# A decoder layer on eight cores: the load of the cached values moves from SyncE's queue to GpSimd's

## The chip, the cores and the metric

The kernel runs on all 8 cores of one Trainium2 chip, the same program on each, with no exchange between them. The metric is the device time in microseconds of the slowest core. A core has TensorE (PE), VectorE (DVE), ScalarE (ACT), GpSimd (POOL or Pool) and SyncE (SP), which here only issues DMAs; 16 DMA engines per core move the data, fed by one hardware queue from SP and one software queue from Pool.

## The reference

One inference step of one decoder layer, for 512 prompt tokens and for 8 sample sequences of 4 tokens each. Each core takes 64 prompt tokens and one sample sequence, so 68 rows, and reads all weights. What matters here is the cross attention; for the sample the keys and values come from a cache:

```python
def _cross_attn(h, k, v, w_q, w_o):
    Bn, L, _ = h.shape
    q = (h @ w_q).reshape(Bn, L, N_XHEADS, XHEAD_DIM)
    s = jnp.einsum('blhd,bmhd->bhlm', q, k).astype(jnp.float32) / math.sqrt(XHEAD_DIM)
    p = jax.nn.softmax(s, axis=-1).astype(h.dtype)
    o = jnp.einsum('bhlm,bmhd->blhd', p, v).reshape(Bn, L, D_MODEL)
    return o @ w_o

    mk, mv = _mem_kv(mem_prompt, norm_mem[l], w_k[l], w_v[l])
    xp, npool, nconv = _layer(xp, mk, mv, zp, zc, 0, *lw)                # prompt
    xs, spool, sconv = _layer(xs, cache_mem_k[l], cache_mem_v[l], ...)   # sample: cached keys and values
    # in _layer: mixing sub-layer, then cross attention, then squared-ReLU MLP, each added to x
```

## The kernel before

All weights are streamed once, in 240 units of 128 x 2048 float32 (1024 KB) each, numbered 0 to 239 in the order of the stages (`STAGES`): mix 0 to 31, out 32 to 47, two slices 48 to 51, q 52 to 67, k 68 to 81, v 82 to 95, o 96 to 111, up 112 to 175, down 176 to 239. A unit goes through four engines: SP loads it into a buffer (`raw`), ACT copies it to a rounded copy (`cut` in the ACT block, the line 697 of the profile, `high<-raw`), DVE subtracts that from it (`low`, line 737), and PE multiplies both parts with the tokens (line 1091). PE then counts `units_used` up.

There are 8 buffers (`RING`), and from unit 96 on four more. `slots()` works out which load goes into which buffer and which unit held it before; SP waits until that unit is used; the profile puts this wait down to the line of the load that it holds, 509 (`weights`) or 511 (`own`, the core's own order of columns). In the k and v stages load n takes the buffer of unit n - 8, so load 89 needs unit 81, load 92 unit 84, load 93 unit 85; loads 95 to 97 need unit 87; loads 98 to 103 need units 88 to 93, as 96 and 97 go into the first two of the additional buffers.

SP's loads are one list in program order: a wait ahead of one load holds all behind it. Four other loads are put into that list at fixed places (`OTHER_LOADS`, line 123): the memory rows, a small map, the cached keys and the cached values. The cached values (2048 KB) come ahead of load 89 (`LAST["k", 7] + LAG["cache_v"]` is 81 + 8). Their tile `CACHE_V` lies in the room of the turned memory rows, `mem_turned_high`, which the scores read; so SP first waits for `scored` to reach 4, which is when PE has done the last of four groups of scores. By the lists of work behind each unit (`AFTER`) that group comes after unit 84. The reader of the cached values is `sample_out`, line 1195, after unit 92.

Pool only issues small DMAs: three loads at the start, five stores of rows (`rows_stored`), the two stores of keys and values (`kv_out`, at about 200 us), and then it waits for these stores to land.

Of the kernel before, what the change touches and what calls it, by code (L numbers as in the profile page):

```python
# [77 lines left out]
def plan():  # L78

    first, last, units = {}, {}, 0  # L80
    for stage, blocks, whole in STAGES:
        for b in range(blocks):
            count = whole - 1 if stage == "k" and key_block(b)[0] == 0 else whole // 2 if (stage, b) == ("v", 0) else whole
            first[stage, b], last[stage, b] = units, units + count - 1
            units += count
    return first, last, units


FIRST, LAST, SPLITS = plan()
# [7 lines left out]
def own_rows(b):  # L97
# [5 lines left out]
    if stage == "k":  # L103
# [9 lines left out]

LAG = {
    "split_slice": 3, "turn_v": 2,
    "mem": 0, "w_pool": 1, "cache_k": 4, "cache_v": 8, "extra_0": 0, "extra_1": 8, "fold": 2,
    "pool_diff": 1, "pool_map": 3, "conv": 0, "gate": 1, "turn_mem": 3, "sample_scores": 2,
    "fold_k": 1, "split_k": 1, "scores": 3, "softmax": 0, "probs": 1,
    "turn_probs_0": 4, "turn_probs_1": 4, "mem_mix": 1, "fold_v": 1, "sample_out": 1, "sample_turn": 2}
ACT_LAG = {"conv": 4, "fold_out": 1}  # L120
DVE_LAG = {"conv": 4, "fold_out": 1, "probs": 1, "pool_diff": 3}

OTHER_LOADS = {FIRST["mix", 1] + LAG["mem"]: "mem", FIRST["mix", 1] + LAG["w_pool"]: "w_pool", FIRST["q", 0] + LAG["cache_k"]: "cache_k",
               LAST["k", 7] + LAG["cache_v"]: "cache_v"}
assert len(OTHER_LOADS) == 4

EXTRA = 2
EXTRA_FROM = [(FIRST["o", 0] + LAG["extra_0"], LAST["v", 1]), (FIRST["o", 0] + LAG["extra_1"], LAST["v", 3])]
# [23 lines left out]
def copies_through(b):  # L152
    return sum(COPIES[x] for x in BLOCKS[:BLOCKS.index(b) + 1])
# [148 lines left out]
def build(nc, weights, mem, w_pool, own, cache_k, cache_v, x_t, params, band, state_pool, state_conv,  # L302
          y_t, kv_out, pool_prompt, conv_prompt, pool_sample, conv_sample):
    ctx = ExitStack()
    with ctx:
# [7 lines left out]
        def at(name, shape, dtype, offset):  # L313
            return nc.alloc_sbuf_tensor_at(name, shape, dtype, offset=offset)
# [36 lines left out]
        CACHE_V = at("cached_values", [P, MT, D], F32, mem_at + MT * D * 4)  # L351
# [49 lines left out]
        def sem(name):  # L401
            return ctx.enter_context(nc.semaphore(name))

        raw_loaded = [sem(f"raw_loaded_{s}") for s in range(RING + EXTRA * len(EXTRA_FROM))]
        mem_loaded, w_pool_loaded, cache_k_loaded, cache_v_loaded = (sem(f"{n}_loaded") for n in ("mem", "w_pool", "cache_k", "cache_v"))
# [14 lines left out]
        scored, sample_scored, sample_cleared = sem("scored"), sem("sample_scored"), sem("sample_cleared")  # L420
# [11 lines left out]
        def raw(n):  # L432
            slot = SLOTS[n][0]
            return RAW[:, slot, :] if slot < RING else MORE_RAW[(slot - RING) // EXTRA][:, (slot - RING) % EXTRA, :]
# [38 lines left out]
        def piece(p):  # L473
            return slice(PK * p, PK * p + PK)
# [4 lines left out]
        with nc.Block() as block:  # L479

            @block.sync
            def _(sp):
                for p in range(PIECES):
                    sp.dma_start(X[:, piece(p), :], x_t[:, piece(p), :]).then_inc(x_loaded[p], 16)
                sp.dma_start(PAR[:, :], params).then_inc(par_loaded, 16)
                for n in range(SPLITS):
                    other = OTHER_LOADS.get(n)
                    if other == "mem":
                        sp.dma_start(MEMR[:, :, :], mem).then_inc(mem_loaded, 16)
                    elif other == "w_pool":  # L490
                        sp.dma_start(W_POOL[:, :], w_pool).then_inc(w_pool_loaded, 16)
                    elif other == "cache_k":

                        sp.wait_ge(rows_stored, 16 * 5)
                        sp.wait_ge(units_used, LAST["mix", 3] + 1)
                        sp.dma_start(CACHE_K[:, :, :], cache_k).then_inc(cache_k_loaded, 16)
                    elif other == "cache_v":

                        sp.wait_ge(scored, 4)
                        sp.dma_start(CACHE_V[:, :, :], cache_v).then_inc(cache_v_loaded, 16)  # L500
                    slot, _, before = SLOTS[n]
                    if before is not None:

                        sp.wait_ge(units_used, before + 1)
                    elif slot >= RING:

                        sp.wait_ge(units_used, EXTRA_FROM[(slot - RING) // EXTRA][1] + 1)
                    if n in SHARED_SPLITS:
                        sp.dma_start(raw(n), weights[SHARED_SPLITS.index(n)]).then_inc(raw_loaded[slot], 16)
                    elif len(OWN_ROWS[n]) == 1:  # L510
                        sp.dma_start(raw(n), own[OWN_ROWS[n][0]]).then_inc(raw_loaded[slot], 16)
                    else:

                        to = raw(n).rearrange("p (e k n) -> p e k n", e=2, n=SLICE)
                        cols = slice(0, SLICE) if n <= LAST["v_slice", 0] else slice(SLICE, 2 * SLICE)
                        for e, row in enumerate(OWN_ROWS[n]):
                            sp.dma_start(to[:, e, :, :], own[row].rearrange("p (k n) -> p k n", n=HD)[:, :, cols]).then_inc(raw_loaded[slot], 16)
                for p in range(PIECES):

                    sp.wait_ge(normal, PIECES * FINAL + p + 1)  # L520
                    sp.dma_start(y_t[:, piece(p), :], XG[:, piece(p), 0:T]).then_inc(y_stored, 16)
                sp.wait_ge(y_stored, 16 * PIECES)

            @block.gpsimd
            def _(pool):
                pool.dma_start(U[TH:UROWS, :], state_pool).then_inc(state_loaded, 16)
                pool.dma_start(Z[TZ:ZROWS, :], state_conv).then_inc(state_loaded, 16)
                pool.dma_start(BAND[0:UROWS, :, :], band).then_inc(state_loaded, 16)
                pool.wait_ge(state_loaded, 48)

                pool.wait_ge(copied, copies_through(("mix", 0)))
                pool.dma_start(pool_prompt, U[OWN - KEEP:OWN, :]).then_inc(rows_stored, 16)
                pool.dma_start(pool_sample[0:KEEP - DEC, :], U[TH + DEC:UROWS, :]).then_inc(rows_stored, 16)
                pool.dma_start(pool_sample[KEEP - DEC:KEEP, :], U[OWN:T, :]).then_inc(rows_stored, 16)
                pool.wait_ge(z_made, 2)
                pool.dma_start(conv_prompt, Z[OWN - TAPS + 1:OWN, :]).then_inc(rows_stored, 16)
                pool.dma_start(conv_sample, Z[T - TAPS + 1:T, :]).then_inc(rows_stored, 16)
                for n in (1, 0):

                    pool.wait_ge(kv_copied, 2 - n)  # L540
                    pool.dma_start(kv_out[n], KV[n][:, :, :]).then_inc(kv_stored, 16)
                pool.wait_ge(rows_stored, 16 * 5)
                pool.wait_ge(kv_stored, 32)

# [809 lines left out]
```

## Time and profile before

| | us |
|---|---|
| median of 3 runs | 852.2 (850.55, 852.2, 869.3) |
| the profiled execution | 849.0 |
| its span on the slowest core, core 7 | 847.2 |
| spans of the other cores | 833.6 to 843.8 |

| engine | busy us | share of the span |
|---|---|---|
| PE | 762.3 | 90% |
| DVE | 660.7 | 78% |
| ACT | 562.9 | 66% |
| POOL | 5.6 | 1% |

The profile is that of core 7. Times count from the start of its span. PE, DVE and ACT are busy when an instruction executes; SPq is the queue of SP, whose waits and issues are listed apart. DMA share is the mean busy share of the core's 16 DMA engines, GB/s what they moved. A chain of waits is followed back from the last instruction, at each step to what released it; a DMA in it is counted from its issue to its landing, time in the queue included.

### The profile page before, as it was taken

The page shows a single profiled execution, that of the slowest core. Times are in us where ns is not written, and L with a number is a line of the kernel's source. Part 1 is how long each engine was busy: PE and PEld are TensorE (multiplying, and loading weights), DVE is VectorE, ACT ScalarE, POOL GpSimd, SP SyncE. Part 2 cuts the span into 40 slices and gives each one's busy share as a digit, 9 for nine tenths or more (in the row PEclk, how much of TensorE's full clock was granted, in tenths as well). Part 3 has the DMA queues.
Part 4 walks back from the last instruction along what each step waited for, and adds up shares of the span by engine and source line. Part 5 has one row for each costly group of instructions (what it writes and reads, how often), then busy time and mean ns, then how long its engine had stood idle before and what let it go on. Part 6 is the DMA issues. An engine that isn't in the chain of part 4 may idle for free.

```text
span 847.2 us, 9307 instructions; the slowest of 8 cores (833.6 to 847.2 us)
## 1 busy us (share of the span) xinstructions
PE 762.3 (90%) x3562; PEld 474.1 (56%) x3562; DVE 660.7 (78%) x741; ACT 562.9 (66%) x697; POOL 5.6 (1%) x14
## 2 busy tenths in 40 slices
PE   3859999999996978799979999999999999999994
PEld 2536666687644767675645666555555454554442
DVE  6648898987776967579887988887888677787774
ACT  5465767856766665667766777776777666666662
POOL 0000000000000000000000000000000000000000
PEclk9979999999998989989979999999999999999997
DMA  8999999999999851899999999999999999999982
GB/s 262 328 332 331 334 336 333 329 315 347 319 340 330 260 202 50 257 337 331 341 336 334 332 338 337 335 339 326 342 340 337 335 331 339 341 335 335 331 280 27
DMA packets 42092, 261.91 MB, mean 309 GB/s; under 512 B 6385, under 2 KB 11121, under 8 KB 11328
## 3 DMA queue, kind: packets, MB, share of 16 engines
q1 hardware_dynamic: 41616, 260.48, 92.9%
q0 software_dynamic: 432, 0.84, 0.4%
q8 instruction: 28, 0.46, 0.2%
q14 instruction: 16, 0.13, 0.1%
HBM read 260.08 MB, written 1.22 MB: 308 GB/s over the span
## 4 chain that ended last, share of the span: by engine, by line
DMA 42%; PE 39%; DVE 10%; ACT 7%; issue 2%; SPq 0%; DVEq 0%; ACTq 0%
DMA raw<-weights 37%; PE main L1091 33%; DVE low L737 5%; DMA raw<-own 4%; ACT high L697 4%; PE scores L1212 2%; PE side L1245 1%; ACT main_out L579 1%; DVE folded_sum L759 1%; PE scores L1010 1%; PE side L1111 1%; DVE mem_mixed L876 1%; PE main L1010 1%; ACT mem_mixed L652 1%; PE side L1120 1%
## 5 line engine op out<-in xcount | busy, mean ns | idle before, releaser
L737 DVE TENSOR_TENSOR low<-raw,high 128x1024 fp32r<-128x1024 f32 x384 | 449.7, 1221 | 112.4 <-ACT high L697 111.9
L697 ACT ACTIVATE high<-raw 128x1024 fp32r<-128x1024 f32 x384 | 382.4, 1052 | 145.0 <-DMA raw<-weights 109.8
L1091 PE MATMUL main<-high,tokens 128*68 128x512 f32 x896 | 246.2, 397 | 4.9 <-issue 3.1
L1091 PEld LDWEIGHTS main<-high,tokens 128*68 128x68 f32 x896 | 122.1, 139 | 87.5 <-ACT high L697 6.2
L1091 PE MATMUL main<-high,hidden 128*68 128x512 f32 x512 | 140.4, 396 | 4.9 <-ACT high L697 4.0
L737 DVE TENSOR_TENSOR more_low<-more_raw,high 128x1024 fp32r<-128x1024 f32 x96 | 112.7, 1221 | 22.0 <-ACT high L697 21.9
L697 ACT ACTIVATE high<-more_raw 128x1024 fp32r<-128x1024 f32 x96 | 96.2, 1052 | 38.3 <-DMA more_raw<-weights 33.6
L1091 PE MATMUL main<-low,tokens 128*68 128x512 f32 x344 | 108.7, 397 | 2.9 <-DVE low L737 1.9
L1091 PEld LDWEIGHTS main<-high,hidden 128*68 128x68 f32 x512 | 68.0, 138 | 59.6 <-ACT high L697 14.0
L1091 PEld LDWEIGHTS main<-low,tokens 128*68 128x68 f32 x344 | 45.8, 138 | 40.5 <-DVE low L737 13.5
L1091 PE MATMUL main<-low,hidden 128*68 128x512 f32 x168 | 54.1, 403 | 2.4
L1091 PE MATMUL main<-high,mix_high 128*70 128x512 f32 (+2 forms) x128 | 42.9, 418 | 12.1 <-ACT high L697 8.3
L1091 PE MATMUL main<-low,mix_high 128*70 128x512 f32 (+2 forms) x128 | 42.6, 415 | 2.6 <-DVE low L737 2.3
L1091 PE MATMUL main<-high,mix_low 128*70 128x512 f32 (+2 forms) x128 | 42.5, 415 | 0.0
L579 ACT ACTIVATE main_out<-main 68x512 f32<-68x512 f32 (+2 forms) x52 | 27.9, 583 | 16.9 <-PE main L1091 16.0
L1091 PEld LDWEIGHTS main<-low,hidden 128*68 128x68 f32 x168 | 20.6, 138 | 26.8 <-DVE low L737 17.5
L1091 PE MATMUL main<-more_low,tokens 128*68 128x512 f32 x104 | 32.8, 396 | 0.9 <-DVE more_low L737 0.7
L1091 PEld LDWEIGHTS main<-high,mix_high 128*70 128x70 f32 (+2 forms) x128 | 18.7, 151 | 25.3 <-ACT high L697 10.2
L1091 PE MATMUL main<-more_low,hidden 128*68 128x512 f32 x88 | 28.2, 402 | 1.9 <-DVE more_low L737 1.3
L1091 PEld LDWEIGHTS main<-low,mix_high 128*70 128x70 f32 (+2 forms) x128 | 19.1, 152 | 16.0 <-DVE low L737 4.4
L1091 PEld LDWEIGHTS main<-high,mix_low 128*70 128x70 f32 (+2 forms) x128 | 19.3, 151 | 12.6 <-issue 2.2
L1091 PE MATMUL main<-high,mem_mixed 128*128 128x512 f32 (+1 forms) x64 | 24.0, 385 | 1.1 <-DVE mem_mixed L876 1.1
(152 smaller groups left out, 586.4 us busy)
## 6 DMA issues: line engine op xcount, KB each, us to landing
raw<-weights SPq DMA_DIRECT2D x134, 1024.0 KB, 29.8
raw<-own SPq DMA_DIRECT2D x54, 1024.0 KB, 20.2
more_raw<-weights SPq DMA_DIRECT2D x42, 1024.0 KB, 32.3
more_raw<-own SPq DMA_DIRECT2D x6, 1024.0 KB, 25.5
raw<-own SPq DMA_DIRECT2D x8, 512.0 KB, 10.8
mem_rows<-mem SPq DMA_DIRECT2D x1, 2048.0 KB, 32.3
cached_keys<-cache_k SPq DMA_DIRECT2D x1, 2048.0 KB, 27.4
cached_values<-cache_v SPq DMA_DIRECT2D x1, 2048.0 KB, 10.0
```

Of the source, the lines that this page charges most:

```text
L579: act.activation(MAIN_OUT[0:rows, c, 0:cols], main_bank(b, c)[0:rows, 0:cols], ACT.Copy).then_inc(copied, 1)
L652: act.activation(PM[pair][:, k, :, 0:OWN], side(what, pair, g)[:, kk * P:kk * P + P].rearrange("p (h t) -> p h t", t=OWN), ACT.Copy, scale ...
L697: act.activation(high_of(n)[:, cols], raw(n)[:, cols], ACT.Copy).then_inc(high_ready, 1)
L737: return dve.tensor_tensor(ins_out, whole, high.bitcast(F32), ALU.subtract)
L759: return dve.tensor_reduce(FOLDED_SUM[:, ks, :], rows, AX.X, ALU.add)
L876: ins = dve.scalar_tensor_tensor(PM[pair][:, k, :, OWN:2 * OWN], side(what, pair, g)[:, kk * P:kk * P + P].rearrange("p (h t) -> p h t", t ...
L1010: ins = pe.matmul(KV_SUMS[n][a], cols, rows, start=k == 0 and x == 0, stop=k == KT - 1 and x == 2)
L1091: ins = pe.matmul(main_bank(b, c)[0:rows, 0:cols], tokens, w[:, kk, cols * c:cols * c + cols], start=start and x == 0, stop=stop and x == ...
L1111: ins = pe.transpose(turned(F[:, c, :], PK, P)[:, x, :], MAIN_OUT[:, c, P * (x - skip):P * (x - skip) + P], ident)
L1120: ins = pe.transpose(out[:, x, :], MAIN_OUT[0:T, c, P * x:P * x + P], ident[0:T, 0:T])
L1212: ins = pe.matmul(SCORES[pair + 1], q[:, k, :, :].rearrange("p h t -> p (h t)"), rows[:, k, :], start=k == 0 and x == 0, stop=k == KT - 1 ...
L1245: ins = pe.matmul(out[:, P * kk:P * kk + P], MEMR[:, mt, P * k:P * k + P], PT[:, pair + 1, mt, :], start=mt == 0, stop=mt == MT - 1)
```

## The change

The entry `cache_v` leaves SP's list of other loads, and with it SP's wait for the four groups of scores. Pool issues the same load, after its two stores of keys and values and behind the same wait. The semaphore that counts the landing, the tile and the reader stay.

```diff
-    "mem": 0, "w_pool": 1, "cache_k": 4, "cache_v": 8, "extra_0": 0, "extra_1": 8, "fold": 2,
+    "mem": 0, "w_pool": 1, "cache_k": 4, "extra_0": 0, "extra_1": 8, "fold": 2,
...
-OTHER_LOADS = {FIRST["mix", 1] + LAG["mem"]: "mem", FIRST["mix", 1] + LAG["w_pool"]: "w_pool", FIRST["q", 0] + LAG["cache_k"]: "cache_k",
-               LAST["k", 7] + LAG["cache_v"]: "cache_v"}
-assert len(OTHER_LOADS) == 4
+OTHER_LOADS = {FIRST["mix", 1] + LAG["mem"]: "mem", FIRST["mix", 1] + LAG["w_pool"]: "w_pool", FIRST["q", 0] + LAG["cache_k"]: "cache_k"}
+assert len(OTHER_LOADS) == 3
...
-                    elif other == "cache_v":
-
-                        sp.wait_ge(scored, 4)
-                        sp.dma_start(CACHE_V[:, :, :], cache_v).then_inc(cache_v_loaded, 16)
...
                     pool.wait_ge(kv_copied, 2 - n)
                     pool.dma_start(kv_out[n], KV[n][:, :, :]).then_inc(kv_stored, 16)
+                pool.wait_ge(scored, 4)
+                pool.dma_start(CACHE_V[:, :, :], cache_v).then_inc(cache_v_loaded, 16)
                 pool.wait_ge(rows_stored, 16 * 5)
                 pool.wait_ge(kv_stored, 32)
```

## Rows read from the trace of the kernel before

**Rows 1.** The page: GB/s in 40 equal slices; the chain that ended last, by engine.
```profile
GB/s 262 328 332 331 334 336 333 329 315 347 319 340 330 260 202 50 257 337 331 341 336 334 332 338 337 335 339 326 342 340 337 335 331 339 341 335 335 331 280 27
...
DMA 42%; PE 39%; DVE 10%; ACT 7%; issue 2%; SPq 0%; DVEq 0%; ACTq 0%
```

**Rows 2.** The chain in order of time, from 580 us: start, length, what.
```profile
580.13 34.30 DMA raw<-weights
...
782.73 34.14 DMA raw<-weights
816.89 1.07 ACT high L697
```

**Rows 3.** DMA issues from 310 to 341, then 352 to 400 us: count, KB, us to landing.
```profile
raw<-own SPq DMA_DIRECT2D x3, 1024.0 KB, 6.0
...
raw<-own SPq DMA_DIRECT2D x10, 1024.0 KB, 21.9
```

**Rows 4.** Windows: length, busy PE, PEld, DVE, ACT, POOL; clock, DMA share, GB/s.
```profile
321.80:341.80 20.00, 17.46 (x117) 15.78 (x117) 14.47 (x23) 12.93 (x24) 0.00 (x0) 0.91 0.01 2
341.80:367.50 25.70, 19.87 (x109) 17.06 (x108) 15.33 (x28) 15.17 (x28) 0.00 (x0) 0.87 0.99 308
...
444.00:600.00 156.00, 152.40 (x683) 88.68 (x682) 128.41 (x128) 114.80 (x139) 0.00 (x0) 1.00 1.00 335
```

**Rows 5.** The SP queue's waits on cores 7 and 5: total us, times, longest.
```profile
SPq L500 <- PE scores L1212: 24.1, 1, 24.1
...
SPq L500 <- PE scores L1212: 24.3, 1, 24.3
```

**Rows 6.** SP's timeline: start, length, line, what, count.
```profile
290.81 25.57 SPq L511 DMA_DIRECT2D raw<-own  x5
340.49 0.33 SPq L500 DMA_DIRECT2D cached_values<-cache_v  x1
340.86 9.92 SPq L511 DMA_DIRECT2D raw<-own  x7
```

**Rows 7.** PE's timeline: the last matmuls of units 81, 84 and 85.
```profile
324.03 0.63 PE L1091 MATMUL main<-low,queries 128*128 128x512 f32 x2
...
333.62 0.40 PE L1091 MATMUL main<-low,mem_mixed 128*128 128x512 f32 x1
...
343.13 0.40 PE L1091 MATMUL main<-low,mem_mixed 128*128 128x512 f32 x1
```

**Rows 8.** DMA issues of the whole execution: count, KB, us to landing.
```profile
cached_values<-cache_v SPq DMA_DIRECT2D x1, 2048.0 KB, 10.0
...
kv_out<-v_slice_out POOLq DMA_DIRECT2D x1, 256.0 KB, 7.6
...
pool_prompt<-u POOLq DMA_DIRECT2D x1, 60.0 KB, 6.0
```

**Rows 9.** ACT's timeline on core 7, then core 5; brackets: idle before, releaser.
```profile
354.43 2.00 ACT L697 ACTIVATE high<-raw 128x1024 fp32r<-128x1024 f32 x2 [4.67 <-DMA raw<-own]
...
346.85 2.01 ACT L697 ACTIVATE high<-raw 128x1024 fp32r<-128x1024 f32 x2 [0.83 <-DMA raw<-own]
```

**Rows 10.** PE's timeline from 350 us; last, a piece of the chain.
```profile
359.16 3.78 PE L1245 MATMUL side<-probs_turned,mem_rows 128*128 128x128 f32 x16 [4.30 <-DVE mem_mixed L876]
...
375.08 1.92 PE L1195 MATMUL scores<-cached_values,probs_turned 128*32 128x512 f32 x16
...
386.05 16.62 PE main L1091 x72
```

**Rows 11.** Timelines of POOL and of DVE about two of Pool's stores.
```profile
54.25 0.52 POOL L532 DMA_DIRECT2D pool_prompt<-u  x1 [51.22 <-ACT u L573]
...
200.06 0.57 POOL L541 DMA_DIRECT2D kv_out<-v_slice_out  x1 [91.08 <-DVE v_slice_out L848]
...
57.46 0.17 DVE L726 TENSOR_SCALAR mem_var<-mem_squares 128x2 f32<-128x2 f32 x1 [3.33 <-ACT mem_turned_high L585]
...
199.69 4.62 DVE L737 TENSOR_TENSOR low<-raw,high 128x1024 fp32r<-128x1024 f32 x4
```

## The prediction

> **What bounds the kernel now.** I read the page first. Its 40 slices show the DMA engines nearly full from end to end, at 330 to 340 GB/s, except in slices 13 to 16 (counted from 0: 260, 202, 50, 257), while the chain that ended last is 42% DMA and 39% PE [rows 1]. TensorE looks 90% busy, but the chain in order of time says which of the two sets the end: from 580 us on it consists of weight loads of about 34 us from issue to landing, each followed by one ACT cut, DVE work and a little PE [rows 2]. A load that meets no other lands in 6.0 us [rows 3], so 34 us is a full queue, and the last 250 us go at the DMA's pace, about 335 GB/s [rows 4]. One load of 1024 KB (1.049 MB) takes 1.049 / 0.335 = 3.13 us of that stream. So a stretch in which the DMA engines idle is paid for at the end, unless something later makes it good; the hole in slices 13 to 16 is what to look into.
>
> Its bottom is the stretch from 321.8 to 341.8 us: 20.0 us at 2 GB/s [rows 4]. The waits of the SP queue name the cause: one wait of 24.1 us at line 500, for the scores; core 5 has it with 24.3 us [rows 5]. In SP's timeline five weight loads (84 to 88) go out from 290.81 to 316.38 us, then nothing until the cached values at 340.49; behind them loads 89 onwards follow from 340.86 [rows 6]. Only the cached values need the scores. Load 89 needs unit 81's buffer, which PE left at 324.03 + 0.63 = 324.66 us; units 82 to 84 follow, four such rows in all, at 329.1, 332.2 and, the last, 333.62 + 0.40 = 334.02, which frees the buffers of loads 90, 91 and 92 [rows 7]. Four loads, 4.19 MB, stand behind a wait that isn't theirs.
>
> **The change, part by part.** SP loses its wait and one issue (0.33 us [rows 6]). Loads 89 to 92 go out when their buffers are free, at 324.7, 329.1, 332.2 and 334.0. The first three are alone or nearly so and land some 6.0 us later: 330.7, 335.1, 338.2; the fourth follows at about 338.2 + 3.1 = 341. In the stream these four are worth 4 x 3.13 = 12.5 us, and all of it falls into the hole.
>
> What the hole keeps: load 93 needs unit 85, which ends at 343.13 + 0.40 = 343.53 [rows 7], a time set by the scores and unit 85's own work, which the change does not touch. The cached values were issued at 340.49 and the engines moved again at 341.8, so an issue takes about 1.3 us to reach data. The stream therefore takes up again with load 93 at 343.53 + 1.3 = 344.8 at the latest, or with the cached values a little earlier. Before, it took up at 341.8: a loss of 3.0 us. If Pool's load starts as promptly as SP's did, at 342.2, the loss is 0.4; if it comes late, loads 93 and 94 run singly, at 6.0 - 1.3 = 4.7 us instead of 3.13, and lose 2 x 1.6 = 3.2 more. So the DMA stream is ahead by 12.5 - 0.4 = 12.1 at best and by 12.5 - 3.0 - 3.2 = 6.3 at worst. I take 12.5 - 3.0 = 9.5, as Pool's own loads show no prompter start: 256 KB took 7.6 us [rows 8], where at the stream's whole rate the data are 0.8 us.
>
> Does the lead survive until the end? It would not if the stream ran dry later because buffers came free too slowly. The compute chain gains less than the DMA: load 89, out at 340.86, held ACT for 4.67 us before its cut at 354.43 [rows 9], and PE sat idle 4.30 before the mixing product at 359.16 [rows 10]. With load 89 there since 330.7 both go, so the chain moves up by about 4.3. The stream leads by 9.5, so buffers come free 5.2 us later relative to it. Loads issued from 352 to 400 took 21.9 us to land, against 6.0 for a lone one [rows 3]: 15.9 us of queue, of which 5.2 go. On a core where ACT waited less, 0.83 us on core 5 [rows 9], at most 8.7 go. The stream stays fed. From 386 on PE needs 16.62 / 6 = 2.77 us for a unit of 12 matmuls [rows 10], less than the 3.13 of a load, so PE catches up with the lead of the stream: 5.2 / 0.36 = 14 units, 45 us, and there are over 400 us left. The last load then lands 9.5 us earlier and the tail behind it is as before.
>
> The load on Pool: behind the new wait Pool has nothing left but its two closing waits for stores, so nothing that computes is held up. The issue costs Pool some 0.57 us [rows 11], on no path. The 2048 KB now go through the software queue beside SP's loads. The reader is the sample's product at 375.08 [rows 10], and PE executes in order, so if the values are late all of PE waits. Bounds for the landing: SP's took 10.0 us; Pool's 256 KB took 7.6, and eight times that is 61. Between these, 60 KB took 6.0 and 256 KB 7.6 [rows 8], 1.6 us for 196 KB, so 6.0 + 1.6 x 1988 / 196 = 22 us, which I take, since both ran beside full SP traffic. Issued at about 341, they land at 363; the reader comes at 375.1 - 4.3 = 370.8. They are hidden by 8 us and cost nothing, and they take DMA time as before (2 MB either way).
>
> One rule speaks against this part. Pool's store at 200.06 us was issued as DVE began 4.62 us of weight subtractions, and 256 KB landed after 7.6; the one at 54.25 met a DVE that was idle for 3.33 us up to 57.46, and 60 KB landed after 6.0 [rows 8, 11]. A busy DVE does not show there beyond the difference in bytes. The Trainium skill (SBUF — State Buffer, the box on the "DVE blocks DMA" trap) says that a DVE operation in a two-port mode keeps GpSimd from writing the descriptors of its DMAs; by it the load would start later, by as long as such an operation lasts, and the sum would lose that much of its 8 us of cover. The two rows neither confirm nor exclude it.
>
> **The sum.** 849.0 us of the profiled execution (span 847.2) less 9.5 is 839.5. The runs shown are 850.55, 852.2 and 869.3, median 852.2, so that execution is 3.2 below the median; of the four times the middle two give 851.4. 851.4 - 9.5 = 841.9, and I say 842.0. With 12.1 it is 839, with 6.3 it is 845; I add 2 us either way for the scatter of the runs.
>
> **The rivals.** First, the lead is lost again: the stream runs dry between 370 and 410 us, and only the compute chain's gain is left, 4.3, or less on cores where ACT waited less. Against it stand 15.9 us of queue; for it, that the hole itself came from such a shortage. 852 - 4 = 848.
>
> Second, no change. If a second issuing engine saved only the issue, the time would fall by 0.33 us, to 851. Against it: 20.0 us at 2 GB/s while SP stood at a wait. The Trainium skill (DMA: Bandwidth & Descriptors, Issuing engines are not separate DMA queues) says just that: DMAs from several engines share the same 16 engines, and starting them from more than one saves only the time of the issue. It fits an issue that costs time; here the cost is an order, as loads stand behind a wait.
>
> Third, slower: the cached values come late. PE would stop before the sample's product with unit 92 done, and the buffers free by then feed the stream up to load 102: from 344.8, 2 MB and ten loads, 12 x 3.13 = 37.6, to 382. After the landing 1.9 us of product, about 2 of unit 93 and 1.3 of issue pass before load 103 brings data. All of the gain is gone when that is later than 382 + 9.5, so from a landing at about 386, 45 us after the issue. At the 61 us of plain proportion the landing is at 402, 16 us later: 851 + 16 = 867, just under 2% slower; some 63 us are wanted to be beyond 2%. Against it: 7.6 us for 256 KB in full traffic.
>
> Fourth, more than 12 us. The start of the stream from 341.8 to 367.5 ran at 308 GB/s instead of 335 [rows 4], a loss of 25.7 x 27 / 335 = 2.1 us, which may go beside the 12.1: 837.
>
> **How the numbers follow.** My case (6.3 to 12.1 us gained) gets 0.64, the first rival 0.14, the second 0.07, the third 0.06, the fourth 0.09. For 8 in 10 I take my case, most of the fourth and the better part of the first: 836 to 848. A gain over 2% (17 us) would need nearly the whole hole; I give it 0.06, out of the fourth. Slower by over 2%, half of the third: 0.03. Within 2%, about what a measurement of this kernel can tell from no change: 0.91.
>
> **What would show it.** In the changed profile SP must show no long wait for scores and loads going out near 324.7, 329, 332 and 334; the windows from 326 to 341 some 4 MB instead of none, with a gap of 3 to 4 us about 341 to 345; ACT no wait of 4.7 us for a load near 350, and the sample's product near 369 to 371 without a wait for DMA. From 345 on the DMA share must stay at 1.0; a dip at 370 to 410 is the first rival. If the product waits for the cached values, it is the third. The prediction is wrong if the last weight load does not land 6 to 12 us earlier.

## The result, and the profile after

The changed kernel took 843.5 us in the median of its runs (838.79 to 848.89), the kernel before 853.87 beside it (850.55 to 869.3). The ratio is 0.9896, with a 95% interval of 0.9851 to 0.9942: a gain of 0.0104 x 853.9 = 8.9 us, 5.0 to 12.7 by the interval, so less than 2%. Ratios and intervals, here and in the table below, leave out runs that a second, slower state of the cores disturbed (two of the four of e6), so they are not quotients of the medians. Predicted were 842.0 us and 836 to 848.

First the page of the profiled execution, which took 845.65 us: its span, the granted clock and the GB/s in 40 slices, and the chain that ended last by engine.

```profile
span 843.9 us, 9307 instructions; the slowest of 8 cores (828.2 to 843.9 us)
...
PEclk9988999999998989888877889999999999999997
...
GB/s 261 332 338 336 333 334 337 328 289 337 327 336 331 270 205 190 282 331 343 338 334 332 324 323 332 325 342 333 337 338 338 339 336 335 339 340 337 334 193 26
...
PE 54%; DMA 28%; DVE 8%; ACT 6%; issue 2%; SPq 0%; DVEq 0%; ACTq 0%
```

Slice 15 (counted from 0) moved 190 GB/s where it moved 50 [rows 1]; slices 14 and 16 also rose or held, 205 and 282 for 202 and 257. The next-to-last busy slice, 38, fell from 280 to 193: the stream ends earlier. The chain has turned round, from 42% DMA and 39% PE to 28% and 54% (31% and 51% on core 7): TensorE now holds more of the time than the loads.

The span is that of core 2, and this is not the typical core. The list of cores gives each span and mean granted clock:

```profile
core 0: 828.2 us, clock 0.970
...
core 2: 843.9 us, clock 0.938
core 3: 841.1 us, clock 0.933
...
core 7: 829.5 us, clock 0.971
```

The six cores at 0.967 to 0.971 end at 828.2 to 834.9 us; before, with all eight at 0.965 to 0.972, they ended at 833.6 to 847.2. Core 7, which set the end before, is 17.7 us shorter; 1.9 of this are not the change's, as the scores that release the cached values ended that much earlier already (340.49 and 338.61, the issues behind them). The two that set it now have a lower granted clock. I come back to them below; the steps of the change are read on core 7, whose clock is as high as before and whose rows stand ahead.

SP's waits and timeline answer to [rows 5, 6]. First the longest waits of SP's queue on core 2 (total us, times, longest), then SP's timeline on core 7 (start, length, line, what, count):

```profile
SPq L504 <- PE main L1088: 441.3, 163, 11.3
SPq L506 <- PE main L1088: 165.9, 48, 10.3
```

```profile
288.46 60.17 SPq L506 DMA_DIRECT2D raw<-own  x12
```

No wait for the scores of the cross attention is left (line 1209), and where five loads, a gap of 24 us and seven loads stood, twelve loads go out in one run from 288.46 to 348.63, each as its buffer comes free. The wait has moved to Pool, where nothing is behind it (its timeline on core 7; in brackets the idle time before and what ended it):

```profile
338.61 0.55 POOL L538 DMA_DIRECT2D cached_values<-cache_v  x1 [133.16 <-PE scores L1209]
```

The windows of core 7 (length; busy PE, PEld, DVE, ACT, POOL; granted clock, DMA share, GB/s) show what filled the hole:

```profile
318.00:324.40 6.40, 5.41 (x37) 4.70 (x38) 3.08 (x7) 3.85 (x8) 0.00 (x0) 1.00 0.02 3
324.40:338.60 14.20, 12.12 (x83) 11.19 (x82) 11.39 (x16) 8.44 (x14) 0.00 (x0) 0.88 0.79 294
338.60:340.40 1.80, 1.80 (x13) 1.58 (x13) 0.94 (x4) 1.39 (x3) 0.55 (x1) 1.00 0.02 9
340.40:349.50 9.10, 7.43 (x44) 5.92 (x43) 7.35 (x12) 8.07 (x15) 0.00 (x0) 1.00 0.92 331
349.50:370.00 20.50, 18.32 (x112) 13.84 (x111) 17.39 (x27) 14.16 (x25) 0.00 (x0) 1.00 1.00 328
370.00:444.00 74.00, 67.25 (x290) 40.98 (x289) 64.33 (x77) 53.06 (x66) 0.00 (x0) 0.93 1.00 340
444.00:600.00 156.00, 156.00 (x719) 94.73 (x718) 132.61 (x132) 119.55 (x150) 0.00 (x0) 1.00 1.00 337
```

Of the 20.0 us at 2 GB/s [rows 4], 6.4 remain ahead of load 89, which waits for unit 81. Then 14.2 us at 294 GB/s carry 4.17 MB, the four loads of 4.19. The engines stand still for 1.8 us, from Pool's issue at 338.61 until 340.4, and from there the stream is full to the end of the table.

DMA issues of core 7 (count, KB, median us to landing), 335 to 345 us, then 352 to 400, and the sample's product in PE's timeline:

```profile
cached_values<-cache_v POOLq DMA_DIRECT2D x1, 2048.0 KB, 10.9
...
raw<-own SPq DMA_DIRECT2D x10, 1024.0 KB, 14.4
more_raw<-own SPq DMA_DIRECT2D x4, 1024.0 KB, 14.6
```

```profile
367.44 1.92 PE L1192 MATMUL scores<-cached_values,probs_turned 128*32 128x512 f32 x16
```

The cached values land at 349.5, 18 us ahead of their reader, which waits for nothing. The loads behind them stand 14.4 us between issue and landing where they stood 21.9 [rows 3]: the queue is 7.5 us shorter, because the stream runs ahead of what frees its buffers.

### The profile page after: what moved, and what is told of

It is laid out like the page before. It is cut to its first block, busy times and chain, and to the rows that moved or that the text cites. A ratio compares the mean times of both kernels' runs of the same rounds, so it can differ in the third digit from the quotient of the medians.

```text
span 843.9 us, 9307 instructions; the slowest of 8 cores (828.2 to 843.9 us)
## 1 busy us (share of the span) xinstructions
PE 770.1 (91%) x3562; PEld 487.3 (58%) x3562; DVE 657.3 (78%) x741; ACT 560.2 (66%) x697; POOL 6.2 (1%) x15
## 4 chain that ended last, share of the span: by engine, by line
PE 54%; DMA 28%; DVE 8%; ACT 6%; issue 2%; SPq 0%; DVEq 0%; ACTq 0%
PE main L1088 47%; DMA raw<-weights 14%; DMA more_raw<-weights 8%; DMA raw<-own 6%; DVE low L734 3%; ACT high L694 3%; PE scores L1209 2%; PE side L1242 2%; ACT main_out L576 1%; PE side L1117 1%; DVE mem_mixed L873 1%; PE side L1108 1%; PE scores L1007 1%; ACT mem_mixed L649 1%; DVE folded_sum L756 1%
## 5 line engine op out<-in xcount | busy, mean ns | idle before, releaser
L1088 PE MATMUL main<-high,tokens 128*68 128x512 f32 x896 | 255.5, 409 | 3.2 <-issue 3.1
L1088 PEld LDWEIGHTS main<-high,tokens 128*68 128x68 f32 x896 | 128.3, 145 | 87.4 <-issue 4.2
L1088 PE MATMUL main<-low,tokens 128*68 128x512 f32 x344 | 111.5, 406 | 1.1 <-DVE low L734 0.3
L1088 PEld LDWEIGHTS main<-low,tokens 128*68 128x68 f32 x344 | 48.7, 144 | 36.9 <-DVE low L734 5.5
L1088 PE MATMUL main<-high,mix_high 128*70 128x512 f32 (+2 forms) x128 | 43.5, 423 | 12.7 <-ACT high L694 8.6
L1088 PEld LDWEIGHTS main<-high,mix_low 128*70 128x70 f32 (+2 forms) x128 | 19.4, 152 | 12.7 <-issue 2.5
## 6 DMA issues: line engine op xcount, KB each, us to landing
mem_rows<-mem SPq DMA_DIRECT2D x1, 2048.0 KB, 32.4
cached_values<-cache_v POOLq DMA_DIRECT2D x1, 2048.0 KB, 11.8
```

What stands on the lines that cost most here:

```text
L1088: ins = pe.matmul(main_bank(b, c)[0:rows, 0:cols], tokens, w[:, kk, cols * c:cols * c + cols], start=start and x == 0, stop=stop and x == ...
```

## The experiments

My theory: the last 250 us go at the pace of the stream, and the change is worth the four loads that leave SP's list ahead of the scores; which engine issues the cached values is worth nothing. The rivals: that Pool's second queue is what gains, that only the compute chain gains (4 us), and that a late landing costs. Each group of runs stands beside runs of the kernel before on the same chip; on the chips of these runs that kernel took 836 to 841 us.

| run | median us | ratio to before | 95% interval |
|---|---|---|---|
| a1_changed_again | 825.34 | 0.9854 | 0.9829 to 0.9878 |
| e1_order_alone | 825.83 | 0.9866 | 0.9842 to 0.9889 |
| e2_pool_loads_sp_waits | 837.39 | 1.0003 | 0.9986 to 1.0021 |
| e3_values_twice | 830.58 | 0.9926 | 0.9898 to 0.9953 |
| e4_values_late | 838.35 | 1.0019 | 0.9989 to 1.005 |
| e5_two_loads | 830.77 | 0.9931 | 0.9902 to 0.996 |
| e6_more_pe_before | 856.41 | 1.0153 | 1.0121 to 1.0184 |
| e7_more_pe_changed | 848.62 | 1.0129 | 1.0102 to 1.0156 |
| e8_halves | 830.3 | 0.9896 | 0.9859 to 0.9933 |
| a2_changed_third | 828.68 | 0.9897 | 0.9857 to 0.9937 |
| e9_halves_again | 827.18 | 0.9845 | 0.9801 to 0.9889 |
| a3_changed_fourth | 825.87 | 0.9834 | 0.9787 to 0.988 |

**The changed kernel again** (a1), as the yardstick for those that follow.

> The changed kernel as it is, for a second trace and a narrower interval. My account (SP's order: four loads fall into the hole, the DMA stream is ahead by about 12 us and sets the end): ratio to before 0.987 to 0.992. On cores whose granted clock stays near 0.97 the last weight load lands 8 to 14 us earlier, counted from the start; on a core with a lower clock less. Rival (the gain of the first trace was one core's luck, the slowest core having changed from 7 to 2): 0.995 to 1.000.

0.0146 x 836.4 = 12.2 us of gain, with all eight clocks at 0.965 to 0.979. That is the upper end of my case, 12.1, and not its middle, 9.5.

**The order alone** (e1). The cached values stay in SP's list, four loads later; Pool issues nothing new. Against the kernel before:

```diff
-    "mem": 0, "w_pool": 1, "cache_k": 4, "cache_v": 8, "extra_0": 0, "extra_1": 8, "fold": 2,
+    "mem": 0, "w_pool": 1, "cache_k": 4, "cache_v": 12, "extra_0": 0, "extra_1": 8, "fold": 2,
```

> The load of the cached values stays in SP's queue with its wait for the scores, but stands ahead of load 93 instead of 89; Pool issues nothing new. If SP's order is the cause, loads 89 to 92 go out at 322 to 334 us all the same, the values follow at about 340 and load 93 right behind, and the ratio is that of the changed kernel, 0.990 (0.986 to 0.994). Rival: the software queue beside the hardware queue is the gain, then 1.000. Second rival: Pool's queue costs something, then 0.5 us or more better than the changed kernel.

**Pool's load with SP's wait kept** (e2). Against the changed kernel, ahead of load 89:

```diff
+                    if n == LAST["k", 7] + 8:
+                        sp.wait_ge(scored, 4)
```

> The load goes to Pool as in the change, but SP keeps its wait for the scores ahead of load 89. SP's order as the cause: the hole of about 20 us stays, the stream takes up at about 342 as before, ratio 0.998 to 1.002; ACT's wait of 4.7 us for load 89 shrinks to about 1, as that load no longer stands behind 2 MB. Rival (the compute chain sets the end, ACT's wait was the loss): 4 us faster, 0.995. Rival (the second queue is the gain): 0.990.

The order alone gives the whole gain and the other queue alone gives none: the intervals of e1 and a1 overlap, and e2's holds 1. The GB/s of the 40 slices, of e1 and then of e2, say why, and the window of e2 (core 1) shows the hole:

```profile
GB/s 271 335 346 340 338 341 341 335 334 348 333 337 337 298 198 185 294 342 341 346 330 339 340 342 343 338 337 342 337 342 337 341 341 337 338 339 337 344 245 28
```

```profile
GB/s 265 334 338 341 341 341 338 326 329 343 331 337 326 249 208 65 211 334 340 349 336 327 345 344 342 321 345 341 345 324 344 344 347 324 338 344 349 339 348 38
...
324.00:339.00 15.00, 12.98 (x90) 12.06 (x89) 12.27 (x16) 9.58 (x16) 0.00 (x0) 0.89 0.00 1
```

With Pool's queue and SP's wait, 15.0 us pass at 1 GB/s, and slice 15 is at 65. The Trainium skill (DMA: Bandwidth & Descriptors, Issuing engines are not separate DMA queues) says that DMAs of several engines run on the same 16 engines and that more issuers save only the time of the issue. For the queue as such the runs agree: e2 gains nothing. What an issuer holds up by waiting comes on top, 12.2 us here.

**Two loads instead of four** (e5): as e1, with 10 for 12, so that only loads 89 and 90 go ahead of the wait for the scores.

> The load of the cached values stays in SP's queue with its wait, ahead of load 91 instead of 89 (before) or 93 (the run with the order alone). Two loads instead of four fall into the hole. If each is worth 3.13 us: 6.3 us faster than before, ratio 0.9925 (0.990 to 0.995). Rival (what counts is load 89 alone, for which ACT waited, so that one load is as good as four): 0.986.

0.0069 x 836.8 = 5.8 us (3.3 to 8.2 by the interval), about half of 12.2: 2.9 us for a load, beside the 3.13 of the prediction. This fits a gain in proportion to the loads that fall into the hole.

By itself 5.8 would fit the rival that only the compute chain gains as well. The traces tell the two apart. The sample's product, of e1 (core 0), e5 (core 3) and e2 (core 1):

```profile
362.43 1.92 PE L1195 MATMUL scores<-cached_values,probs_turned 128*32 128x512 f32 x16
```

```profile
369.27 1.92 PE L1195 MATMUL scores<-cached_values,probs_turned 128*32 128x512 f32 x16
```

```profile
370.61 1.92 PE L1194 MATMUL scores<-cached_values,probs_turned 128*32 128x512 f32 x16
```

The cached values were issued right behind the scores, at 333.31, 340.16 and 339.34. From there to the product the compute chain took 29.1 us in e1 and in e5, but e1 gained 11.2 us (9.3 to 13.2) and e5 5.8. In e2 it took 31.3, against 34.6 on core 7 before [rows 6, 10]; over the eight cores the means are 29.1 in e1 and e5, 30.2 in e2 and 32.4 before. So in e2 the chain gained 2.2 us and the time nothing: what the compute chain gains is not what the time gains.

**The cached values twice** (e3): Pool loads the same 2 MB a second time behind the first, and the reader waits for both, so the kernel moves 2 MB more than it needs.

```diff
                 pool.dma_start(CACHE_V[:, :, :], cache_v).then_inc(cache_v_loaded, 16)
+                pool.wait_ge(cache_v_loaded, 16)
+                pool.dma_start(CACHE_V[:, :, :], cache_v).then_inc(cache_v_loaded, 16)
...
-                        pe.wait_ge(cache_v_loaded, 16)
+                        pe.wait_ge(cache_v_loaded, 32)
```

> The changed kernel, in which Pool loads the cached values twice, the second time after the first has landed; the reader waits for both. 2 MB more in the stream, at about 350 to 362 us, ahead of the reader at 367 to 373. If the DMA stream sets the end: 2.10 MB / 0.335 = 6.3 us more than the changed kernel, ratio to before 0.997. Rival (the compute chain sets the end, and transfers hide behind it): as the changed kernel, 0.990.

(0.9926 - 0.9854) x 836.4 = 6.0 us for 2.1 MB, which is 6.3 at 335 GB/s. PE did not wait for the second load: on core 2 it was issued at 350.21 and landed 15.4 us later, at 365.6, and the product came at 368.02. What is added to the stream near 350 us is paid at the end, 480 us later: the stream sets the end, and nothing in between absorbs it.

**The cached values late** (e4): Pool also waits until unit 91, the last of the third block of the v stage, is used. On core 2 of this run the scores ended at 336.24 + 0.41 = 336.65 and the load went out at 364.20, 27.6 us behind them.

```diff
                 pool.wait_ge(scored, 4)
+                pool.wait_ge(units_used, LAST["v", 2] + 1)
```

> The changed kernel, but Pool also waits until unit 92 is done, which is just when PE wants the cached values (364 to 368 us in the last trace). They land some 12 us later, and PE waits for them. By the prediction's working PE's stall costs only what runs the DMA stream dry: loads up to 102 are free to go, and these and the values keep it busy until about 376 to 380; load 103 needs unit 93, at about 366 + 12 + 1.9 + 2 = 382, and 1.3 more to its data. So 4 to 8 us of the 12 of gain are lost: ratio to before 0.990 to 0.995. Rival (each us that PE waits is lost): 0.999 to 1.000. Rival (PE's wait is hidden altogether): 0.985.

The whole gain is gone, 1.0019. Core 2 of this run: Pool's issue, and the reader in PE's timeline; then windows, and SP's timeline.

```profile
364.20 0.55 POOL L539 DMA_DIRECT2D cached_values<-cache_v  x1 [159.22 <-PE main L1089]
...
378.93 3.64 PE L1193 MATMUL scores<-cached_values,probs_turned 128*32 128x512 f32 x16 [13.06 <-DMA cached_values<-cache_v]
```

```profile
340.00:360.00 20.00, 18.05 (x110) 14.96 (x110) 16.14 (x27) 14.85 (x30) 0.00 (x0) 1.00 0.89 274
360.00:380.00 20.00, 5.44 (x28) 3.88 (x32) 9.28 (x13) 6.57 (x8) 0.55 (x1) 0.77 0.99 350
380.00:386.00 6.00, 6.00 (x25) 3.09 (x16) 1.80 (x2) 3.37 (x5) 0.00 (x0) 0.62 0.06 25
...
410.00:440.00 30.00, 28.39 (x135) 17.38 (x133) 25.32 (x30) 18.98 (x24) 0.00 (x0) 0.99 0.99 341
...
386.00:392.00 6.00, 5.15 (x28) 3.79 (x27) 5.88 (x7) 3.62 (x6) 0.00 (x0) 1.00 0.55 183
```

```profile
351.11 34.83 SPq L506 DMA_DIRECT2D raw<-own  x6
389.72 0.80 SPq L506 DMA_DIRECT2D more_raw<-own  x2
```

The values land at 378.8 and PE has stood idle for 13.06 us; the buffers are used up by 380 and the stream is nearly dry for 6 us, then at 183 GB/s for 6 more. Against the 341 GB/s that follow, that is 6 x 316 / 341 + 6 x 158 / 341 = 5.6 + 2.8 = 8.4 us. The stretch from 340 to 360, in which the values would have moved, ran at 274 GB/s and lost up to 20 x 67 / 341 = 3.9 more. Together that is 12.3, about the 12.2 of the gain. PE's own wait of 13.06 us would come to the same, so this run alone does not tell a dry stream from a late compute chain; e2 and e3 do. The six loads up to 385.94 end with load 103, and the next, for an additional buffer, goes out only at 389.72: SP's list holds the ones behind it again.

**More work for PE** (e6 on the kernel before, e7 on the changed one): 64 matmuls of 256 columns on constants are added ahead of unit 116. Nothing reads their output.

```diff
+                        if (b, i) == (("up", 0), 4):
+                            for _ in range(MORE_PE):
+                                pe.matmul(C[:, 0, 0:2 * P], ones, PAR[:, IDENT:IDENT + 2 * P], start=True, stop=True)
```

> The kernel before, with 64 additional matmuls of 256 columns (about 16 us of PE) ahead of unit 116, in the up stage, where in a trace with SP's wait the loads take 20 us and more from issue to landing, at least 14 more than a lone one. That queue hides most of it: 0 to 3 us slower than before, ratio 1.000 to 1.004. Rival (PE sets the end): 1.019.

> The changed kernel with the same additional PE work. Its loads there take only 11 to 15 us to land, 5 to 9 more than a lone one, since the stream's lead came out of this queue. So the work is hidden in part only: 6 to 11 us slower than the changed kernel, ratio to before 0.992 to 0.998, and against the kernel with the same addition only some 2 to 6 us faster. Rival (the lead does not live off the queue, the work is hidden as before): 0.985 to 0.988.

The texts assume 16 us of PE; PE's timeline shows 27.79 in both (e6, core 1):

```profile
449.56 27.79 PE L1260 MATMUL scores<-par 128*128 128x256 f32 x128
```

So the sizes expected don't hold, and the comparison must be made with 27.8. The kernel before pays 0.0153 x 836.8 = 12.8 of it and hides 15.0. The changed kernel pays (1.0129 - 0.9854) x 836.8 = 23.0 and hides 4.8. Its yardstick a1 ran on another chip; with the other ratios of the changed kernel, 0.9834 to 0.9897, it would be 3.1 to 8.4. Of the 12.2 us by which the changed kernel led, 2.0 are left behind this work. GB/s in 40 slices of 1 us, of e6 from 448 and of e7 from 441 us, core 1 of each:

```profile
GB/s 328 311 369 311 311 303 401 328 344 377 319 344 369 352 352 385 295 377 410 369 41 0 0 0 0 0 0 0 0 0 0 0 0 123 279 434 246 287 352 328
```

```profile
442.68 27.79 PE L1257 MATMUL scores<-par 128*128 128x256 f32 x128
...
GB/s 287 319 279 336 352 328 344 328 287 410 385 410 442 377 33 8 0 0 0 0 16 0 0 0 0 0 0 0 0 0 0 0 0 131 328 418 205 188 385 303
```

While PE frees no buffers, the loads already issued keep the engines busy, in the kernel before until 468, 18.4 us after the added work began, in the changed one until 455, 12.3 us after. Then the engines stand for 13 us (468 to 481) and for 19 (455 to 474), near the 12.8 and the 23.0 paid. The lead of the change is drawn from that reserve: the loads that land earlier no longer wait in the queue when something else goes wrong. The traces show 6 us of it and the times 10; the runs don't explain the difference, beyond the uncertainty just named.

**The values in two halves** (e8, e9): Pool issues the first half behind the third group of scores and the second behind the fourth, to fill what is left of the hole. Both were timed beside the changed kernel on the same chip (a2, a3).

```diff
-                pool.wait_ge(scored, 4)
-                pool.dma_start(CACHE_V[:, :, :], cache_v).then_inc(cache_v_loaded, 16)
+                for mt in range(MT):
+                    pool.wait_ge(scored, 3 + mt)
+                    pool.dma_start(CACHE_V[:, mt, :], cache_v[:, mt, :]).then_inc(cache_v_loaded, 16)
```

> The changed kernel, with the cached values loaded in two halves: the first (1 MB), whose room only the first three groups of scores read, as soon as those are done (312 to 316 us), the second after the fourth group as in the change. The DMA engines still idle between load 88 and load 89, for 1 to 6 us by core in the traces of the changed kernel (316 to 326 us); the first half fills it. If the stream sets the end, up to 3 us faster than the changed kernel, at least on cores with the longer gap: ratio to before 0.982 to 0.985 beside 0.9855 for the changed kernel. Rival (the lead is used up: nothing more is to be had as buffers come free too slowly at 370 to 390 us): equal to the changed kernel within 0.001.

> The changed kernel once more, on the same chip as the one with the two halves: 0.983 to 0.988 of before.

> The cached values again in two halves on GpSimd, the first behind the third group of scores and the second behind the fourth, timed beside the changed kernel in the same job. If the first half fills what is left of the hole, 1 MB goes about 7 us earlier, the queue holds some 3 us more and the time is 2 to 5 us below that of the changed kernel, a ratio of 0.980 to 0.984 to the kernel before. If the last stretch is already bounded by TensorE, as a chain of 54% PE in the changed kernel says, the more data ahead is worth nothing and the two agree within 1.5 us.

> The changed kernel beside the halves, in the same job: 0.985 to 0.990 of the kernel before. It is the comparison for the halves: 2 to 5 us above them if the rest of the hole is worth something, within 1.5 us of them if not.

No gain: 830.3 beside 828.68, and 827.18 beside 825.87. No version tried here beats the changed kernel. In the profile of e8, where all clocks were at 0.969 to 0.977, the cores end at 810.5 to 818.0, in that of a3 at 813.8 to 827.9; but medians decide, and those agree within 1.7 us. The fuller hole (slices 14 and 15 of e8 at 249 and 206 GB/s, of a2 at 213 and 198) does show in the traces: on the cores at 0.969 to 0.977 ACT's cut of the last load follows the end of the scores after 462.0 us in e8 and 463.5 in e9, on the mean, and after 465.7 in a2 and 466.3 in a3, so the last load is 3.7 and 2.8 us earlier. Why the medians don't show it was not settled; in four of the six executions of e8, and of a2, a core with a lower clock ends last. The two pairs show what the first result showed, cores with a lower granted clock ending late. The list of cores of a2, then of e9:

```profile
core 1: 829.9 us, clock 0.935
core 2: 817.3 us, clock 0.969
```

```profile
core 1: 835.5 us, clock 0.905
core 2: 811.9 us, clock 0.972
```

In e2, which keeps SP's wait and so has no lead, it is otherwise:

```profile
core 1: 835.7 us, clock 0.968
core 2: 832.2 us, clock 0.939
core 3: 825.9 us, clock 0.942
```

There the cores at 0.94 end no later than the others; in all 7 executions of e2 that have such cores they end between 2.7 us earlier and 1.1 later on the mean. With the reserve drawn down (e6, e7), a slower TensorE might be paid for where it was hidden before. From 444 to 530 us the stream agrees: in the first result core 0 moved 337 GB/s and core 2 moved 327 at a granted clock of 0.85, between its two levels of 2.4 and 1.2 GHz, while core 2 of e2 lost nothing at 0.83:

```profile
444.00:530.00 86.00, 86.00 (x393) 52.05 (x392) 72.08 (x71) 64.85 (x79) 0.00 (x0) 1.00 1.00 337
...
444.00:530.00 86.00, 86.00 (x356) 52.16 (x355) 67.89 (x67) 60.76 (x74) 0.00 (x0) 0.85 1.00 327
```

```profile
444.00:530.00 86.00, 86.00 (x350) 52.24 (x349) 65.84 (x66) 58.37 (x72) 0.00 (x0) 0.83 1.00 340
```

10 GB/s over 86 us are 86 x 10 / 337 = 2.6 us of stream on that core.

But the kernel before speaks against it. It keeps SP's wait as e2 does, and yet in 10 of its executions with cores at 0.928 to 0.945 these cores ended 3.7 to 14.9 us later than the others, 7.5 on the mean; in 6 such executions of the changed kernel it was 2.4 to 13.4 and 8.0. All of e2 ran on one chip, from which the record has no such execution of the kernel before; the chip, or when the clock fell, may be what sets e2 apart. No trace of the kernel before with such cores was kept, and the clock was not set by an experiment. That a lower clock costs the changed kernel more than the kernel before is therefore not shown.

## Where the prediction held, and where it did not

**What bounds the kernel.** Held. 2 MB more cost 6.0 us (e3), two loads instead of four gave half at the same compute chain (e5, e1), and the order without the second queue gave all (e1).

**The four loads in the hole, 12.5 us.** Held: 4.17 MB between 324.4 and 338.6, and the wait is gone from SP's list. ACT no longer waits for a load between 341 and 372 us on core 7.

**How promptly Pool's load starts.** This term was mis-sized. I took a loss of 3.0 us, as if the stream took up again with load 93, and bounded it by 0.4 and 6.2. It took up 1.8 us after Pool's issue, against 1.3 for SP's before; the loss is 0.5. The price of 256 KB in Pool's queue (7.6 us, [rows 8]) says little about when the first data move, and I leaned on it for that. With 0.5 the lead is 12.0, and a1, with all clocks near 0.97, gained 12.2.

**The landing of the values, 22 us.** Mis-sized as well: 10.9 on core 7, 11.8 on core 2, and the cover is 18 us instead of 8. A line through 60 KB and 256 KB does not reach to 2 MB; the row for the same bytes in SP's queue, 10.0, was the nearer one. The rule of the Trainium skill that spoke against this part (SBUF — State Buffer, the box on the "DVE blocks DMA" trap) was not put to the test. On core 7 DVE began four of its weight subtractions, 4.63 us, while the load was moving:

```profile
342.36 4.63 DVE L734 TENSOR_TENSOR low<-raw,high 128x1024 fp32r<-128x1024 f32 x4
```

The engines ran at 331 GB/s from 340.4 to 349.5 all the same, so no lock shows. But data had moved for 2.0 us when these subtractions began, and whether they use the two-port mode of the rule no run here tells.

**The lead survives.** The mechanism was right, the condition was not told in full. I set 15.9 us of queue against a loss of 5.2 to 8.7 and found the stream still fed; it is, from 349.5 on, at 328 to 340 GB/s on core 7, and the queue went down by 7.5 us. The compute chain of core 7 gained 34.6 - 28.8 = 5.8 us from the issue of the values to their product, where I had 4.3. What I left out is what that reserve was for: with it went the cover against more work on TensorE (e6, e7).

My own test was that the last weight load lands 6 to 12 us earlier. The cut behind it, on core 7 before and after:

```profile
827.53 2.01 ACT L697 ACTIVATE high<-raw 128x1024 fp32r<-128x1024 f32 x2 [0.46 <-DMA raw<-weights]
...
810.65 2.01 ACT L694 ACTIVATE high<-raw 128x1024 fp32r<-128x1024 f32 x2 [0.46 <-DMA raw<-weights]
```

That is 16.9 us, outside 6 to 12, but core 7 is the extreme of eight. Counted from the issue of the cached values, which takes out how early the scores ended, the last cut came 479.0 to 487.0 us later on the eight cores before, 482.5 on the mean, and comes 470.2 to 473.2 later on the six cores at 0.967 to 0.971 now, 471.7 on the mean: 10.8 earlier, inside. The two cores at 0.938 and 0.933 need 480.2 and 478.3.

In the profiled execution of the first result these two cores ended last, and the gain was 8.9 instead of 12.2; as the interval of the first reaches to 12.7, this shortfall itself is not beyond doubt. If it is one, 842.0 came near 843.5 by luck: a lead sized 2.5 too small, and some 3 us lost to something that I did not foresee, of which the cores with the lower clock are the likeliest cause but not a shown one.

**PE catches up within 45 us.** Missed. I had the chain pass to the loads again at about 431 us, 45 us behind 386. The chain in order of time of core 7 before, then of core 0 of the changed kernel (clock 0.970; core 7 does so at 612.27):

```profile
531.40 32.06 DMA raw<-weights
```

```profile
598.48 8.28 PE main L1088 x36
606.78 31.10 DMA raw<-weights
```

[rows 2] begin at 580 us and hide what stands ahead of them: in the kernel before, one load at 402.68, then TensorE from 439.51 until 531.40. So PE was behind the loads already, and my 45 us counted only what the change added to that. The change made the stretch longer, by 81 us on core 7, and did not create it. With 220 us left it cost nothing here; by this working a kernel with a shorter second half would lose part of the lead to it.

**The rivals.** Only the compute chain gains, 4 us: it fell, by the 12.2 of a1, by e2, where that chain gained 2.2 and the time nothing, and by e1 against e5; the stream did not run dry either, with 340 GB/s from 370 to 444. No change: e2 is what it would look like, and the changed kernel isn't. More than 12 us: a3 stands at 0.9834, 14 us, but with 10 to 18 by its interval, which holds my 12.1 too, so it is not shown. Late values: not what happened, but my point of decision was too late. I put it at a landing 45 us behind the issue at the end of the scores; in e4 the landing came 378.8 - 336.65 = 42 us behind that end and everything was lost, where by my working some 3 us should have been left. I fed the stream after the landing from units freed at PE's pace; in fact load 103 was alone until 389.72, since loads 104 and 105 wait for unit 95 and hold the list, and PE came back from its 13 us at about half speed, 3.64 us for a product of 1.92.

## What to carry to other kernels

Look for a wait in a queue of loads that only one of its loads needs: what counts is the independent loads behind it, times the stream's price for one, and moving the waiting load later in the same queue is worth as much as another queue. Before counting a lead as safe, read the time from issue to landing as a reserve: the lead is drawn from it, and of 27.8 us of added work 15.0 were hidden before and some 5 after. And price a moved load by the row with its own bytes, not by a line through smaller ones.

## What the runs showed of the hardware

- A 2 MB load in Pool's software queue beside SP's full queue landed nearly as fast as SP's own, in 9.2 to 12.1 us on the eight cores against 7.6 to 10.6, and in 14.6 us in e4 with the stream at 350 GB/s. On core 7 the engines moved again 1.8 us after its issue.
- TensorE came out of an idle stretch of 13.06 us slow: the product took 3.64 us instead of 1.92, at a granted clock of 0.62 from 380 to 386, most of it at the level of 1.2 GHz, and was back at 1.00 from 386 on.
- The 64 added matmuls stand in the trace as 128 records of 27.79 / 128 = 0.217 us. The kernel's own matmuls of 512 columns start 0.23 us apart (the two rows below, of the changed kernel's PE on core 7), so one of 256 columns on plain float32, 0.434 us, cost nearly as much as two of these on operands cut to fp32r.

```profile
369.64 0.40 PE L1088 MATMUL main<-low,mem_mixed 128*128 128x512 f32 x1
369.87 0.40 PE L1088 MATMUL main<-high,mem_mixed 128*128 128x512 f32 x1
```
